# Output product of 16 extra rows in four column quarters of TensorE, tile 0 ahead of them

**Trace summary.** How to read it: one execution, slowest core, us unless ns; L and a number is a source line. 1 busy time by engine, 2 the same in 40 slices (tenths; PEclk the granted TensorE clock), 3 DMA queues, 4 the chain that set the end, 5 groups by cost and what they waited for, 6 DMA issues and landing times. The chain is left out here.

```text
span 2329.1 us, 28490 instructions
## 1 busy us (share of the span) xinstructions
PE 2127.1 (91%) x11572; PEld 1220.6 (52%) x11572; DVE 708.6 (30%) x1558; ACT 523.0 (22%) x1219; POOL 300.2 (13%) x306
## 2 busy tenths in 40 slices
PE   7999999999999999969999898959996999989991
PEld 3446643434545687445555454457754555545550
DVE  1055325343665455452111010151125211101104
ACT  2123221122553145112212112130001212121111
POOL 0000000221332311101111111031000111111101
PEclk9999998999999999979999999979997999999996
DMA  9315242222002222159999999962134999999993
GB/s 345 131 56 185 93 171 91 87 94 72 1 24 90 91 76 76 25 214 395 426 423 423 425 423 416 402 256 90 37 117 176 364 424 424 422 423 424 422 404 137
DMA packets 100664, 545.97 MB, mean 234 GB/s; under 512 B 13376, under 2 KB 27497, under 8 KB 66586
## 3 DMA queue, kind: packets, MB, share of 16 engines
q1 hardware_dynamic: 80950, 504.17, 53.7%
q0 software_dynamic: 19232, 39.56, 4.8%
q10 hardware_dynamic: 340, 0.28, 0.0%
HBM read 538.86 MB, written 28.94 MB: 244 GB/s over the span
## 5 line engine op out<-in xcount | busy, mean ns | idle before, releaser
L751 PE MATMUL ps<-arena,ring 128*128 128x512 f32 (+10 forms) x1968 | 589.9, 460 | 10.6 <-DVE arena L2181 2.2
L751 PEld LDWEIGHTS ps<-arena,ring 128*128 128x128 f32 (+2 forms) x1968 | 354.7, 191 | 233.9 <-issue 192.9
L1210 PE MATMUL ps<-ring,arena 128*64 128x256 f32 x3296 | 375.2, 384 | 6.1 <-ACT arena L1634 3.2
L1210 PEld LDWEIGHTS ps<-ring,arena 128*64 128x64 f32 x3296 | 233.9, 138 | 127.6 <-issue 4.6
L832 PE MATMUL ps<-ring,arena 128*128 128x512 f32 (+1 forms) x560 | 248.1, 600 | 4.9 <-ACT arena L1600 2.6
L1223 PE MATMUL ps<-ring,arena 128*64 128x512 f32 x880 | 206.0, 611 | 26.6 <-DMA ring<-in_moe_w_down_dram 26.6
L2287 DVE SCALAR_TENSOR_TENSOR arena<-arena,ps 128x256 f32<-128x256 f32 x78 | 32.8, 421 | 565.2 <-ACT arena L1644 565.2
L1210 PE MATMUL ps<-arena 128*64 128x256 f32 x1696 | 192.6, 381 | 0.0
L2564 POOL DMA_INDIRECT assignment_rows<-arena x78 | 81.6, 1046 | 797.1 <-ACT arena L1650 754.3
L832 PEld LDWEIGHTS ps<-ring,arena 128*128 128x128 f32 (+1 forms) x560 | 102.3, 186 | 137.7 <-issue 136.7
L1210 PEld LDWEIGHTS ps<-arena 128*64 128x64 f32 x1696 | 119.4, 137 | 60.5
(11 more groups left out here) (312 smaller groups left out, 1825.3 us busy)
## 6 DMA issues: line engine op xcount, KB each, us to landing
ring<-in_moe_w_down_dram SPq DMA_DIRECT2D x45, 2048.0 KB, 27.9
ring<-in_moe_w_up_dram SPq DMA_DIRECT2D x44, 2048.0 KB, 30.8
ring<-in_moe_w_gate_dram SPq DMA_DIRECT2D x43, 2048.0 KB, 25.9
arena<-in_moe_w_gate_dram SPq DMA_DIRECT2D x21, 2048.0 KB
arena<-in_moe_w_up_dram SPq DMA_DIRECT2D x20, 2048.0 KB
arena<-in_moe_w_down_dram SPq DMA_DIRECT2D x19, 2048.0 KB
ring<-in_ada_w_dram SPq DMA_DIRECT2D x12, 2048.0 KB, 8.7
ring<-in_a_w_in_dram SPq DMA_DIRECT2D x12, 1536.0 KB, 11.6
```

Of the source, the lines that this page charges most:

```text
L751: ins = pe.matmul(dst, w, m, start=i == 0, stop=i == len(pairs) - 1)
L1210: ins = pe.matmul(ps[CAP * i:CAP * (i + 1), bank_, 256 * j:256 * (j + 1)], rows_t[:, k, :], w[:, k, 256 * i:256 * (i + 1)], start=k == 0, ...
```

**Starting point.**

| | before |
|---|---|
| median of three runs | 2330.11 us (2327.92 to 2335.69) |
| the profiled execution's own time | 2330.78 us |
| its span | 2329.1 us |
| TensorE busy | 2127.1 us, 91% |
| VectorE busy | 708.6 us, 30% |
| ScalarE busy | 523.0 us, 22% |
| GpSimd busy | 300.2 us, 13% |
| DMA, mean over the span | 234 GB/s |

**Reference program.**

```python
def rglru_mixer(h, w_in, conv_w, conv_b, w_a, b_a, w_i, b_i, lam, w_out):
    ...
    _, hs = lax.associative_scan(_linear_recurrence_combine, (a, b), axis=1)
    return (hs.astype(h.dtype) * y_br) @ w_out
...
h = jnp.concatenate([meta, x], axis=1)          # 16 + 512 rows of 1024
...
    h = layer_norm(ALPHA * h + mixed, ln_g[i, 0], ln_b[i, 0])
    ffn = hierarchical_moe(h, ...)              # router: top 2 of 32 experts
```

**Modification.** The meta rows get a job of their own, `metaC`. Chunk `k` of `yT`, 32 rows of it, is multiplied into PSUM partitions `32 * (k % 4)` onward, so that the chunks are dealt to four column quarters, two chunks each. ScalarE copies the 128 partitions by 1024 columns to SBUF, and a product with `fold_meta`, a sum of identity pieces that VectorE makes before the recurrence, adds the four quarters into the job `outC_4`. Tile 0 now comes first in every order of this stage, and the meta tile second.

```diff
+ORDER_C = (0, 4, 1, 2, 3)
...
-    j += with_router("outC", 0, (4, 0, 1, 2, 3), hold=True)
+    j += ["metaC"] + with_router("outC", 0, ORDER_C, hold=True)
...
+        fold_meta = at(R0 + 7920, META)
+        meta_parts = at(R0 + 5280, D)
...
-            start_out("outC_4", 0, 4, lambda k: yT[:, k, tokens(4)], parts_c, yT_ready)
+            meta_banks = begin("metaC")
+
+            def meta_part(k):
+                w, kk = parts_c[k]
+                o = 32 * (k % 4)
+                for h, b in enumerate(meta_banks):
+                    ins = pe.matmul(b[o:o + 32, :], yT[:, k, 0:32], w[:, kk, 512 * h:512 * h + 512], start=k < 4, stop=k >= 4)
+                return ins
+
+            def meta_out():
+                taken(pe, "metaC")
+                pe.wait_ge(fold_meta_set, 1)
+                b0, b1 = begin("outC_4")
+                pe.matmul(b0[0:META, :], fold_meta, meta_parts[:, 0:512], start=True, stop=True).then_inc(half_out, 1)
+                end(pe.matmul(b1[0:META, :], fold_meta, meta_parts[:, 512:D], start=True, stop=True))
+
+            for k in range(DC - 1):
+                pe.wait_ge(yT_ready, k + 1)
+                meta_part(k)
             start_out("outC_0", 1, 0, lambda k: yT[:, k, tokens(0)], parts_c)
             pe.wait_ge(yT_ready, DC)
-            out_and_turn(3, (4, 0, 1, 2, 3), lambda t, middle: token_major(f"outC_{t}", t, lambda k: yT[:, k, tokens(t)], parts_c, middle),
+            end(meta_part(DC - 1))
+            out_and_turn(3, ORDER_C, lambda t, middle: token_major(f"outC_{t}", t, lambda k: yT[:, k, tokens(t)], parts_c, middle)
+                         if t != 4 else meta_out(),
                          router(0), hold=True)
...
-            normed_and_turned(3, 2, (4, 0, 1, 2, 3), lag=1)
+            done(act, "metaC")
+            free(act.activation(halves(meta_parts), job_pair("metaC"), ACT.Copy), "metaC")
+            normed_and_turned(3, 2, ORDER_C, lag=1)
...
             mark(vec.memset(upad[:, 0:3], 0.0))
+            vec.tensor_reduce(fold_meta, ident[:].rearrange("p (g m) -> p m g", m=32)[:, 0:META, :], AX.X, ALU.add).then_inc(fold_meta_set, 1)
             settle()
...
-            finish_and_turn(3, (4, 0, 1, 2, 3), lambda t, h: residual(2, t, f"outC_{t}", h), logits(0), choose(0, (4, 0, 1, 2, 3)), hold=True)
+            finish_and_turn(3, ORDER_C, lambda t, h: residual(2, t, f"outC_{t}", h), logits(0), choose(0, ORDER_C), hold=True)
...
-            for t in (4, 0, 1, 2, 3):
+            for t in ORDER_C:
                 rows_out(0, t)
```

More of the change, by code:

```diff
@@ L453, in build @@
         meta_back = sem("meta_back")
+        fold_meta_set = sem("fold_meta_set")
         x_in, meta_in, x_back, x1_out, x1_back = (sem(n) for n in ("x_in", "meta_in", "x_back", "x1_out", "x1_back"))
@@ L509, in rows_of @@
             return META if tile == 4 else P
-        LN_TILES = [(l, t) for l, ts in ((0, range(4)), (1, range(4)), (2, (4, 0, 1, 2, 3)), (3, (4, 0, 1, 2, 3)),
+        LN_TILES = [(l, t) for l, ts in ((0, range(4)), (1, range(4)), (2, ORDER_C), (3, (4, 0, 1, 2, 3)),
                                          (4, range(4)), (5, range(4))) for t in ts]
@@ L518, in build @@
         COMBINED = {k: i for i, k in enumerate(k for k in LN_TILES if k[0] in (3, 5))}
-        TURNED = {k: i for i, k in enumerate((k, t) for k in range(6) for t in (((4,) if 2 <= k <= 4 else ()) + (0, 1, 2, 3)))}
+        TURNED = {k: i for i, k in enumerate((k, t) for k in range(6) for t in (ORDER_C if k == 3 else ((4,) if 2 <= k <= 4 else ()) + (0, 1, 2, 3)))}
         def taken(eng, name):
```

**After the run.** Run time stayed within half a per cent, down by 0.22%.

The changed kernel takes 2328.30 us (median of 13 runs, 2323.23 to 2330.73) against 2331.73 us for the kernel before in the same series (13 runs, 2327.92 to 2335.69). The ratio is 0.9978, with a 95% interval of 0.9970 to 0.9985: 5.1 us saved, by the interval 3.5 to 7.0 us. The two medians alone are 3.4 us apart, the two means 4.8: five runs of the changed kernel lie between 2323.2 and 2324.8 us and eight between 2327.8 and 2330.7, and its median falls into the upper group. The profiled execution took 2328.3 us, its span is 2326.5 us.

A forecast was written before the change was run, and what follows sets the result against it. TensorE was taken to set the pace before the routing. The 28 records falling from 12.3 to 3.5 us, less a 1.7 us fold, net about 7 us, or 4 at the halves' rate: 2324.5 us, range 2319.5 to 2331.

The forecast's parts named there:

- TensorE sets the pace, and the rest moves with it: Output product before the routing: TensorE runs without visible gap, so its saving there moves the whole remainder by the same amount.
- fourfold for a net 7 us: Meta rows' chunks 0 to 6: quarters overlap fourfold, 28 records take about 3.5 us instead of 12.3; net about 7 us.
- twofold for 4: Meta rows' chunks 0 to 6: at the rate of two halves, 28 records take 6.4 us; net about 4 us.
- a queue that holds the next quarter, for 1: Next quarter waits until the one before starts its last record: 28 records take 22 steps, 9.6 us; net 1 us.
- VectorE's bound: Before the second full tile: VectorE's router parameters and memsets free tile 0's banks at about 951.3, capping the gain near 7.4 us.
- ScalarE's copy: Copy of the four parts before the fold: lies beside tile 0's last chunk and costs under 1 us.
- The way to slower: Narrow products lower the clock in the 14 us behind, or copy and bank stall TensorE; fold unpaid: 2338 us; slower 0.05.
- The point of 2324.5 us: Whole kernel: likeliest time, from a saving of 4 to 7 us; faster by over 0.3% 0.35, within 0.3% 0.60.

**Why the prediction was right, and which terms were off.**

The prediction was a saving of 4 to 7 us and 2324.5 us, range 2319.5 to 2331. The measured ratio is 0.9978 (0.9970 to 0.9985), a saving of 5.1 us, and the median is 2328.30 us against 2331.73 before. The main cause is the overlap of the four column quarters: with all chunks put into one quarter and the rest left as changed, the meta rows' first seven chunks (28 records in the trace) take 13.87 instead of 5.34 us, the stage to the write of the experts' order 96.96 instead of 89.20, and the program is 1.0012 times the kernel before, 7.9 us above the changed kernel by the two ratios. The new order of the tiles alone gave a ratio of 1.0006 (0.9998 to 1.0015), no gain.

- **TensorE sets the pace, and the rest moves with it.** Right. It has no gap in the 40 us of the output product before the change, and from the write of the experts' order to the end both kernels need the same time, 1305.3 and 1305.1 us (1303.8 to 1305.7 in four variants). What was saved ahead of the routing, 5.5 us, came through whole, as far as a spread of 2 us lets it be seen.
- **Three sizes of overlap were left open: fourfold for a net 7 us, twofold for 4, and a queue that holds the next quarter, for 1.** Fourfold is the true one. Corrected for the granted clock the 28 records take 3.5 us of full clock with quarters, 7.0 with halves and 12.1 with one part. Those are 2, 4 and 7 rounds, where a round is one chunk in each part, side by side, and lasts 1.74 us. The sum for the halves had 6.4 us and a net of 4, since it divided 28 records by two; with halves the stage took 92.60 us, 2.1 less than before. The thought that a second product in the same quarter holds those behind it was wrong: with neighbouring products always in different quarters the 28 records took 5.33 us, with pairs in the same quarter 5.34. The Trainium skill's page "TensorEngine Tiling (Array Packing)", section "Theoretical Speedup", has up to 4x where the small dimension is at most 32; this case agrees: 12.1 us against 3.5 is 3.4x, where seven rounds against two make 3.5x.
- **The fourfold net of 7 us was a little too large at its source.** The last chunk took 1.84 us and the fold 1.82 us where 1.7 was put for each, and the meta rows' first seven chunks saved 8.5 us (13.87 in one part, 5.34 in four) where 8.8 was put. All of it was priced at full clock; the clock is at half level at the start of the product in both kernels and costs both 1.7 us, so it drops out of the difference. TensorE was 6.5 us ahead when the second full tile began.
- **What the prediction did not have is the 1 us lost behind that point.** The order with the meta tile second puts a wait of 0.32 us for VectorE in front of a router product, also seen with the order changed alone. And in this trace the granted clock fell around the last transposes ahead of the routing: 8 records took 1.85 us against 1.19 before. In four variants they took 1.08, 1.45, 1.80 and 1.89 us. The kernel with all chunks in one quarter, at 1.08 us, has the changed order and jobs too, so this part goes with when the clock falls and not with the order or the jobs. The lead of 6.5 us less 0.3 or so less 0.7 is the 5.5 us of the stage. The forecast of 4 to 7 us held because this loss fell where doubt on the overlap had been allowed for, not because the loss was foreseen.
- **VectorE's bound, put at a gain of 7.4 us, was near but not reached.** The second full tile needs the banks of tile 0, and VectorE frees them only after the router's parameters have landed and its fields are cleared. They landed 11.8 us after VectorE's last operation of the recurrence, and its wait for TensorE's first half tile fell from 7.07 to 0.75 us. By these rows little more could have been gained there on TensorE alone; no run went past the bound.
- **ScalarE's copy was rightly left out of the sum.** It runs from 951.59 to 952.61 us, beside tile 0's last chunk, and the fold begins at 953.39.
- **The way to slower, a lower granted clock behind the narrow products, did not come.** The clock is at half level for some 3.4 us at the start of the product in both kernels, whether the products are full-width or narrow.
- **The point of 2324.5 us lay 3.8 us under the median.** It was counted from the median of three runs, 2330.11; over 13 runs the kernel before stood at 2331.73, which is 1.6 us of it. The other 2.2 us are the 5.6 us put for the saving against the 3.4 us between the medians; against the 5.1 us of the ratio only 0.5 is left. Single runs of either kernel spread over 7 us, so the point is no finer test than that.

**What to carry to other kernels.**

Here a product with few stationary rows cost as much as a full one: seven chunks in one quarter took 12.1 us of full clock, the same seven of a tile of 128 rows 12.28. Dealing the contraction to four column quarters and adding them with one more product pays, and most where the chunks fill whole rounds: here 13.87 us of seven chunks became 5.34, for 1.8 us of folding and a copy of 1.02 us that lay beside other work. Count rounds, not records: the chunk that comes last and alone keeps its full price (1.84 us). And look at what the engines behind it wait for before asking for more, since here the next bound stood 0.75 us away.

**What the runs showed of the hardware.**

The order of issue between quarters did not matter: 5.33 and 5.34 us with neighbouring products always in different quarters and with pairs in the same one. The records start closer together than they last. The kernel after shows it for the narrow products and their weight loads (minimum, median and maximum in ns, first and last start), and in slices of half a microsecond (PE busy, granted clock, DMA share, GB/s):

```profile
L1184 PEld LDWEIGHTS ps<-ring,arena x32: 106/110/178, 932.1 to 950.5; 128*32 128x32 f32 x32
L1184 PE MATMUL ps<-ring,arena x32: 590/779/1061, 932.2 to 951.0; 128*32 128x512 f32 x32
```

```profile
932.00:932.50 0.50, 0.34 (x4) 1.00 0.00 0
932.50:933.00 0.50, 0.50 (x8) 0.90 0.00 0
933.00:933.50 0.50, 0.50 (x8) 0.50 0.15 33
...
936.00:936.50 0.50, 0.50 (x6) 0.69 0.00 0
```

Four records, those of the first chunk, all in one quarter, are in flight in the first 0.34 us after the start at 932.16, though none of the 32 lasts under 0.59 us. Where they wait, in front of the array or in it, no run here shows.

The granted clock falls to half level (0.50, 1.2 GHz) within 1.1 us of the output product's start, after TensorE had idled 1.89 and 2.63 us around the last gate products, and comes back 3.4 us later (in the rows above from about 932.9 to 936.3), with full-width products and with one, two or four parts in use. It stretched the 28 quarter records from 3.5 to 5.34 us; half of 3.4, about 1.7 us, is what it costs in every variant.
